# Feed-forward: the first chunk's gate product of each full tile on GpSimd instead of VectorE

**Profile.** One profiled execution on the slowest core, in us unless ns is written; L12 is line 12 of the kernel. 1 busy time (PEld: TensorE's weight loads), 2 busy tenths in 40 slices (PEclk: granted clock), 3 DMA queues, 4 the chain that ended last, 5 costly groups with the idle time before them and its releaser, 6 DMA issues.

```text
span 2490.9 us, 39033 instructions; the slowest of 8 cores (2480.2 to 2490.9 us)
## 1 busy us (share of the span) xinstructions
PE 2102.4 (84%) x14772; PEld 1138.7 (46%) x14772; DVE 1812.8 (73%) x3258; ACT 1358.6 (55%) x2572; POOL 537.2 (22%) x1205
## 2 busy tenths in 40 slices
PE   3778764668898899999988888895899899999994
PEld 2556532324444344444434565664444344444441
DVE  3566689975444899999994656654435699999996
ACT  3676652253433865666545656553434656655665
POOL 1344320001110221222221232221111212222211
PEclk9888885678999999999997999997999999999996
DMA  9212200126997312330325211206889403302104
GB/s 187 62 51 52 51 5 1 26 39 98 163 117 108 54 16 36 51 52 1 60 48 94 60 51 60 60 18 109 139 126 139 69 1 52 51 9 44 26 1 151
DMA packets 157372, 158.19 MB, mean 64 GB/s; under 512 B 9328, under 2 KB 128512, under 8 KB 157184
## 3 DMA queue, kind: packets, MB, share of 16 engines
q0 software_dynamic: 97296, 101.25, 28.1%
q1 hardware_dynamic: 59888, 54.45, 7.5%
HBM read 228.90 MB, written 28.02 MB: 103 GB/s over the span
## 4 chain that ended last, share of the span: by engine, by line
PE 59%; DVE 20%; ACT 10%; issue 5%; DMA 3%; POOL 2%; DVEq 0%; SPq 0%; POOLq 0%; ACTq 0%
PE bank L487 18%; PE bank L1261 9%; PE bank L506 8%; PE bank L870 5%; PE bank L1022 5%; PE bank L1663 4%; PE bank L1306 3%; DVE s_cc L584 2%; DVE s_x L611 2%; PE bank L334 2%; DVE s_cc L586 2%; DVE s_x_h L342 1%; DVE s_c_S L1401 1%; ACT s_x_sq L316 1%; ACT s_f_sq L316 1%
## 5 line engine op out<-in xcount | busy, mean ns | idle before, releaser
L487 PE MATMUL bank<-s_f_h,s_wup 128*128 128x512 bf16 (+1 forms) x3520 | 638.8, 342 | 16.6 <-DVE s_x L611 14.2
L487 PEld LDWEIGHTS bank<-s_f_h,s_wup 128*128 128x128 bf16 x3520 | 295.3, 98 | 354.2 <-DVE s_x L611 16.8
L553 ACT COPY s_ext<-bank 128x512 f32<-128x512 f32 (+1 forms) x440 | 221.8, 504 | 232.2 <-PE bank L487 232.1
L506 PE MATMUL bank<-s_yb,s_wdn 128*128 128x512 bf16 (+1 forms) x1760 | 331.1, 345 | 20.4 <-ACT s_cc L556 18.8
L556 ACT ACTIVATE s_cc<-bank,s_cb,s_cw 128x512 f32<-128x512 f32 (+1 forms) x440 | 313.0, 713 | 0.0
L584 DVE SCALAR_TENSOR_TENSOR s_cc<-s_ext,s_cw,s_cc 128x512 f32<-128x512 f32 (+1 forms) x440 | 287.0, 652 | 21.0 <-ACT s_cc L556 18.8
L586 DVE SCALAR_TENSOR_TENSOR s_cc<-s_ext,s_cw,s_cc 128x512 f32<-128x512 f32 (+1 forms) x440 | 289.7, 658 | 15.5
L451 POOL COPY s_tail<-s_ext 128x2 f32<-128x2 f32 x352 | 123.6, 351 | 642.5 <-ACT s_ext L553 640.7
L506 PEld LDWEIGHTS bank<-s_yb,s_wdn 128*128 128x128 bf16 x1760 | 148.3, 98 | 194.4 <-ACT s_cc L556 27.2
L611 DVE TENSOR_TENSOR s_x<-s_x,bank 128x512 f32<-128x512 f32 x384 | 233.4, 679 | 0.0
L564 ACT ACTIVATE s_sa<-s_cc 128x512 f32<-128x512 f32 (+1 forms) x220 | 122.2, 556 | 135.6 <-DVE s_cc L586 134.9
(11 more groups left out here) (414 smaller groups left out, 3354.0 us busy)
## 6 DMA issues: line engine op xcount, KB each, us to landing
s_wup<-ffn_up POOLq DMA_DIRECT2D x20, 1024.0 KB, 13.6
s_x_kt<-kTc POOLq DMA_DIRECT2D x32, 512.0 KB, 19.5
s_x_vt<-vc POOLq DMA_DIRECT2D x32, 512.0 KB, 17.2
s_wdn<-ffn_dn POOLq DMA_DIRECT2D x10, 1024.0 KB, 20.2
s_x<-xT SPq DMA_DIRECT2D x8, 1024.0 KB, 27.0
s_wkv<-wkv POOLq DMA_DIRECT2D x8, 1024.0 KB, 22.6
s_c_sl<-st_gla SPq DMA_DIRECT2D x32, 256.0 KB, 3.0
gla_s<-s_c_sl SPq DMA_DIRECT2D x32, 256.0 KB, 2.2
```

What stands on the lines that cost most here:

```text
L487: i = pe(T.matmul(ps[:, :n], f_wup[r][:, k, half, 128 * j:128 * j + 128], f_h[ti][:, k, :], start=(k == 0), stop=(k == KD - 1)))
L506: i = pe(T.matmul(ps[:, :n], f_wdn[r][:, j, 128 * oc:128 * oc + 128], f_yb[si % 2][:, j, :n], start=(j == 0), stop=(j == gs - 1)))
L553: act(A.copy(ev[:, :, 2:L + 2], pv)).then_inc(*ext_ok.done(l, si, j, half))
```

**Timings so far.**

| | before |
|---|---|
| time, median of 3 runs (lowest to highest) | 2496.4 us (2491.18 to 2502.91) |
| the profiled execution: its own time; span of the slowest core | 2492.74 us; 2490.9 us |
| TensorE (PE) busy | 2102.4 us, 84% |
| VectorE (DVE) busy | 1812.8 us, 73% |
| ScalarE (ACT) busy | 1358.6 us, 55% |
| GpSimd (POOL) busy | 537.2 us, 22% |
| chain that ended last | PE 59%, DVE 20%, ACT 10% |

**Reference program.**

```python
def conv_ffn(h, w_up, conv_w, conv_b, w_down, prev):
    """up-projection -> causal depthwise conv (width 3) -> SiLU(a) * b -> down-projection."""
    L = h.shape[1]
    up = h @ w_up
    ext = jnp.concatenate([prev.astype(up.dtype), up], axis=1)
    c = conv_b + conv_w[0] * ext[:, 0:L]
    for j in range(1, CONV_W):
        c = c + conv_w[j] * ext[:, j:j + L]
    a, b = jnp.split(c, 2, axis=-1)
    y = (jax.nn.silu(a) * b).astype(h.dtype)
    return y @ w_down, ext[:, L:]
```

**Patch.** In every full tile the product of the first chunk (j = 0) is issued by GpSimd, after its tail copy for the first half of the second chunk. The other chunks' products and those of the sample tiles stay on VectorE. The engines that waited for the first product now wait for GpSimd's semaphore.

```diff
--- before.py
+++ after.py
@@ -385,6 +385,7 @@
     tap1_ok = sg("ffn_tap1", dve)
     tap0_ok = sg("ffn_tap0", dve)
     y_ok = sg("ffn_y", dve)
+    yp_ok = sg("ffn_y_pool", pool)
     xf_ok = sg("ffn_x", dve)
     ffn_steps = [(g, ti) for g in range(NG) for ti in range(NTF)]
 
@@ -426,6 +427,21 @@
         if down_free is not None:
             pool.wait_ge(down_free)
         pool(G.dma_start(out=f_wdn[r][:, :gs, :], in_=I["ffn_dn"][l][c0:c0 + gs].rearrange("j p n -> p j n"))).then_inc(*ld_wdn[r].dma(l, g))
+
+    def y_on_pool(si, j):
+        return j == 0 and not tl512[ffn_steps[si][1]][2]
+
+    def y_done(l, si, j):
+        return (yp_ok if y_on_pool(si, j) else y_ok).at(l, si, j)
+
+    def y_product(e, h, l, si, j, q):
+
+        n = tl512[ffn_steps[si][1]][1]
+        if si >= 2:
+            e.wait_ge(dn_ok.at(l, si - 2, KD - 1))
+        e.wait_ge(tap0_ok.at(l, si, j, 1))
+        e.wait_ge(silu_ok.at(l, si, j))
+        return e(h.tensor_tensor(f_yb[si % 2][:, j, :n], f_sa[(q // 2) % 2][:, :n], f_cc[q % 4][:, :n], ALU.mult))
 
     def pool_ffn(l):
         pool.wait_ge(tail0_ok.at(l))
@@ -449,6 +465,8 @@
                 else:
                     pool.wait_ge(pre_ok.at(l, si, j, half))
                     pool(G.tensor_copy(f_tail[:, c:c + 1, :], ev[:, :, L:L + 2])).then_inc(*post_ok.done(l, si, j, half))
+                    if (j, half) == (1, 0):
+                        y_product(pool, G, l, si, 0, q - 1).then_inc(*yp_ok.done(l, si, 0))
             if ti == 0 and g + 1 < NG:
                 pool_ffn_load(l, g + 1)
             if l == 0 and (g, ti) == (NG - 2, 2):
@@ -502,7 +520,7 @@
             ps = bank("dns", l, si)[:, NS * oc:NS * oc + NS] if smp else take(("dn", l, si, oc), turn(0, 8), xf_ok.at(l, si, oc))
             pe.wait_ge(ld_wdn[r].at(l, g))
             for j in range(gs):
-                pe.wait_ge(y_ok.at(l, si, j))
+                pe.wait_ge(y_done(l, si, j))
                 i = pe(T.matmul(ps[:, :n], f_wdn[r][:, j, 128 * oc:128 * oc + 128], f_yb[si % 2][:, j, :n],
                                 start=(j == 0), stop=(j == gs - 1)))
             i.then_inc(*dn_ok.done(l, si, oc))
@@ -552,13 +570,13 @@
             act.wait_ge(up_ok.at(l, si, groups[g][1] - 1, 1) if smp else up_ok.at(l, si, j, half))
             act(A.copy(ev[:, :, 2:L + 2], pv)).then_inc(*ext_ok.done(l, si, j, half))
             if q >= 4:
-                act.wait_ge((silu_ok if half == 0 else y_ok).at(l, o[0], o[1]))
+                act.wait_ge(silu_ok.at(l, o[0], o[1]) if half == 0 else y_done(l, o[0], o[1]))
             act(A.activation(cv, pv, AF.Identity, bias=f_cb[:, c:c + 1], scale=f_cw[:, c, 2:3])).then_inc(*cc0_ok.done(l, si, j, half))
             if half == 1:
                 it = q // 2
                 if it >= 2:
                     o = ffn_order[2 * (it - 2)]
-                    act.wait_ge(y_ok.at(l, o[0], o[1]))
+                    act.wait_ge(y_done(l, o[0], o[1]))
                 functions(SILU)
                 act.wait_ge(tap0_ok.at(l, si, j, 0))
                 act(A.activation(f_sa[it % 2][:, :n], f_cc[(q - 1) % 4][:, :n], AF.Silu)).then_inc(*silu_ok.done(l, si, j))
@@ -584,12 +602,8 @@
             dve(V.scalar_tensor_tensor(cv, ev[:, :, 1:L + 1], f_cw[:, c, 1:2], cv, ALU.mult, ALU.add)).then_inc(*tap1_ok.done(l, si, j, half))
             dve.wait_ge(tap1_ok.at(l, si, j, half))
             dve(V.scalar_tensor_tensor(cv, ev[:, :, 0:L], f_cw[:, c, 0:1], cv, ALU.mult, ALU.add)).then_inc(*tap0_ok.done(l, si, j, half))
-            if half == 1:
-                if si >= 2:
-                    dve.wait_ge(dn_ok.at(l, si - 2, KD - 1))
-                dve.wait_ge(tap0_ok.at(l, si, j, 1))
-                dve.wait_ge(silu_ok.at(l, si, j))
-                dve(V.tensor_tensor(f_yb[si % 2][:, j, :n], f_sa[(q // 2) % 2][:, :n], f_cc[q % 4][:, :n], ALU.mult)).then_inc(*y_ok.done(l, si, j))
+            if half == 1 and not y_on_pool(si, j):
+                y_product(dve, V, l, si, j, q).then_inc(*y_ok.done(l, si, j))
             t = f_norm_next(si, j, half)
             if t is not None:
                 dve_ffn_norm(l, t)
```

**Effect.** Run time went up by 0.57%.

The changed kernel takes 2511.66 us, the median of 12 runs, where the kernel before takes 2496.28; the ratio is 1.0057, with a 95% interval of 1.0041 to 1.0073. (The ratio leaves out runs in which a die's clock was lower, which the median still holds; 2496.28 times 1.0057 is 2510.5 us.) The change makes the kernel slower by about 14 us. The profiled execution took 2503.49 us, with a span of 2501.6 us.

What follows compares the result with a forecast made beforehand. The prediction took TensorE and VectorE as full in the steady feed-forward and VectorE as pacing the first and last groups; plus 8 us in the steady groups and plus 8 in those made plus 16, 2512 us, range 2496 to 2526.

Steps and rivals of the forecast that it cites:

- The main cause: Full tiles: GpSimd's multiply shuts out VectorE's taps, which read two SBUF operands, for nearly all of its 1.27 us.
- TensorE and VectorE both full in the steady part: Steady feed-forward: TensorE busy 89.92 of 90 us, VectorE 85.16, mostly handoffs besides; VectorE has about 1% of room.
- The net cost of a full tile: Each full tile: plus 1.27, minus 0.69 for the product, minus 0.1 of idle time, about 0.5 us more.
- the 1.487 us that the forecast took as its sign: Stage where GpSimd multiplies: a VectorE operation with two SBUF operands, median 0.475 us, took up to 1.487 us.
- the 0.79 us of the sum: Each full tile: VectorE's relief, the product's 0.69 us and about 0.1 us of idle time before it.
- The steady groups: 360 us with 17 full tiles: 8.5 us more, less VectorE's room; about plus 4, plus 8 over both layers.
- a room of 3.9 to 4.5 us: Steady 360 us: the part of the added 8.5 us that VectorE's room was to take up.
- The first and last groups: First and last group of each layer: 16 tiles paced by VectorE at 0.5 us each, plus 8 us.
- The strongest way to the other side: GpSimd's product shuts nothing out; 16 tiles paced by VectorE gain 0.79 us each, 2484 us; chance of faster 0.08.
- The condition that it named: For 2484 us: GpSimd's product falls into moments when VectorE waits for ScalarE or reads PSUM.

**Why the prediction was right, and which of its terms were off.**

The forecast was slower, 2512 us; measured were 2511.66 us, ratio 1.0057 (1.0041 to 1.0073). The main cause is the one that it named. GpSimd's multiply reads SBUF for 1.27 us; VectorE's tap, the scalar_tensor_tensor that adds one term of the convolution and reads two SBUF operands, is held back meanwhile and takes 1.50 us instead of 0.75. That is shown, not argued: with a memset of 1.30 us in place of the multiply, in the same order and behind the same semaphores, and the product left out, the tap takes 0.75 us and the kernel's ratio is 0.9997 (0.9977 to 1.0018). With the product left out and nothing in its place the ratio is 0.9989 (0.9971 to 1.0007), so GpSimd's time and order alone cost nothing that shows. That the total came within a microsecond is in part luck: three terms were off, and their errors cancelled.

TensorE and VectorE both full in the steady part, the four middle groups of hidden chunks of each layer: held. TensorE was busy 89.92 of 90 us before and 89.63 after, and a middle group can't go below 85.92 us, where it stayed even with the product left out altogether.

The net cost of a full tile (512 tokens), forecast as the multiply's 1.27 us less the product's 0.69 less 0.1 of handoff, about 0.5 us: 0.45 us in the timeline, but put together otherwise. The forecast had VectorE stand still for nearly all of the 1.27 us. Of these, 0.31 pass while VectorE waits for ScalarE's next result, and about 0.20 cost nothing, since the tap ends 0.55 after the multiply and not a whole 0.75; what VectorE feels is 0.75. The trace of before had such a pair: an instruction of the norm that takes 0.475 us alone took 1.27 beside a GpSimd multiply of 1.28 that had started 0.31 earlier, 0.79 more and not 1.28 (the 1.487 us that the forecast took as its sign ran beside two multiplies in a row). What the missing product gives back is less than the 0.79 us of the sum, since behind it stands ScalarE: from the start of the first chunk's last tap to the start of the second tap of the half chunk behind it VectorE took 2.24 us, and 1.94 with the memset, 0.30 less. So plus 0.75, minus 0.30. Two errors of about 0.5 us each cancelled.

The steady groups, forecast as 0.5 us in each of 17 tiles a layer less a room of 3.9 to 4.5 us, plus 8 us over both layers: core 5 lost 4.4. The cost before the room was 32 tiles at 0.45 us, 14.4 us and not 17, and the room was 10.0 and not 8 to 9. Most of it is VectorE's idle time before its first taps (of the two that each half chunk has), as forecast: in these eight groups it was 9.3 us before; after, 11.5 us stand where the missing product was, and 0.7 are left of the rest, so 8.6 were used up.

The first and last groups, forecast as 16 tiles at 0.5 us, plus 8: core 5 lost 4.9 in the first groups and 7.2 in the last, 12.1 together (core 2 lost 8.9). This term was too small, by 0.9 to 4.1 us, and it made up for the steady groups. In the first groups three of a layer's four multiplies ran beside an instruction that they made 0.9 to 1.0 us longer, not 0.75. In the last groups the excess goes with TensorE's clock, which the sum left out. In layer 0 the granted clock was 1.00 there before and 0.96 to 0.99 after. In layer 1 the five cores whose granted clock was 0.92 before took 65.96 to 66.22 us; after, the three at 0.92 took 67.60 to 67.87, about 1.7 more or 0.4 a tile, and the five at 0.88 took 69.97 to 70.06. This is read from the two profiled executions; no run changed the clock alone.

The strongest way to the other side, 2484 us by 0.79 us gained in each of 16 tiles that VectorE paces, was wrong by its size even on its own terms. With the product left out on both engines the first groups took 96.13 and 95.22 us against 95.23, and the kernel's ratio was 0.9989 (0.9971 to 1.0007): about 3 us and not 12.6. That VectorE was busy 66.82 of 70 us there didn't mean that any of its instructions could be taken out with profit: without the product, TensorE's matmuls were the whole chain of core 5 in those 70 us (on core 2 three tenths of it). That shows one limit behind VectorE and not every one. The condition that it named, the multiply in moments when VectorE reads PSUM, is real: with the last chunk's product on GpSimd beside the residual adds (PSUM result plus `x`), in the 38 full tiles where no weight loads follow, the kernel is faster than before, ratio 0.9975 (0.9963 to 0.9987).

What stays open: why the granted clock fell to 0.88 on five cores in the last group of layer 1 and stayed at 0.92 on three, and what holds the first groups at 95.2 us with the product left out. No run separates these.

**What to carry to other kernels.**

In these runs, work moved from VectorE to GpSimd was free beside VectorE instructions with one SBUF operand; beside taps that read two it was paid twice, by 1.27 us instead of 0.69 and in VectorE's own time. Choose the place by what VectorE executes at that moment (here the adds from PSUM) and by what stands behind it in GpSimd's own order: beside the adds in all 48 full tiles, ten of them with weight loads behind the multiply, the move lost 0.46%; without those ten it won 0.25%. And ask what ends the wait next: a product of 0.69 us taken out of a full VectorE gave 0.30 us, because ScalarE was the next to be waited for.

**What the runs showed of the hardware.**

- A GpSimd multiply with two SBUF inputs (128x512, f32 to bf16) takes 1.27 us, where VectorE takes 0.69, a factor of 1.84. The Trainium skill, "GPSIMD Engine Reference", section "Elementwise — side-by-side cycle accounting", has 1.96 for an f32 add of 2048 columns; for this shape the measured 1.84 counts.
- It holds back a VectorE instruction with two SBUF operands until it is over (0.75 becomes 1.50 us; up to 1.71 in the changed kernel). It does not hold back residual adds with one operand in PSUM and one in SBUF: 681 ns a piece over 143 of them, and 678 to 684 ns in the 110 on core 5 that ran beside a multiply.
- A GpSimd memset of 1.30 us holds back no tap: the longest of 440 taps took 782 ns.
- The exclusion works the other way too: GpSimd's two-column copies take 0.18 us alone or beside the adds from PSUM and up to 0.74 beside a tap, in the kernel before too; and the multiply took 1.79 us where a tap had begun 0.09 us before it, while that tap kept its 0.75.
